# Gating and transposing the first row during attention, and two output-weight blocks with their low parts outside the weight ring

### Which function is being tuned?

```python
y = jnp.concatenate([y_a, y_b, y_c, y_d], axis=-1) * jax.nn.silu(g_lat)
x_new = layer_norm(alpha * x + gate[:, None] * (y @ w_out), ln_g, ln_b)
if not ctx_out:            # layer 1 makes no context rows
    return x_new, None
...
yc = jnp.concatenate([yc_a, yc_b, yc_c, yc_d], axis=-1) * jax.nn.silu(g_ctx)
cx_new = layer_norm(alpha * cx + gate_c * (yc @ w_out), ln_g, ln_b)
```

### Which lines change?

Silu and gating of rows 0 to 2 (ScalarE) and 0 to 1 (VectorE) are put into the last steps of the attention loop, behind a wait for the gate rows; the norms of the heads take one more step in every third iteration, and what is left of them is finished two iterations before the end. TensorE transposes row 0 before the barrier. Behind the barrier the engines take the half rows of row 0 and the first weight blocks in turn; the dummy matmuls of `keep_going` are 10 in one place instead of 12 and 3 in two. In layer 1 blocks 0 and 1 have their low parts written into two rows of `yt_lo` that layer 1 doesn't use, so that their ring slots are free once they are split (`ring.add(..., True)`), and the high part of block 7 has a place of its own.

```diff
--- before.py
+++ after.py
@@ -160,16 +160,20 @@
     return ap.rearrange("p (n s h) -> p n s h", s=2, h=h)
 
 
+
+MOVED = {(0, 0): (), (0, 1): (), (1, 0): (0, 1), (1, 1): ()}
+
+
 def later_ada(l):
 
     return [(l, 4), (l, 5)] + [(l + 1, n) for n in range(6)]
 
 
 def list_weights(ring, a):
-    def rows(key, w, c0, n, per=2):
+    def rows(key, w, c0, n, per=2, moved=()):
         v = w.rearrange("(k p) n -> p k n", p=P)
         for i in range(KT // per):
-            ring.add(key + (i,), v[:, per * i:per * i + per, c0:c0 + n], (per, n))
+            ring.add(key + (i,), v[:, per * i:per * i + per, c0:c0 + n], (per, n), i in moved)
 
     def cols(key, w, c0, split=False):
         v = w.rearrange("(k p) n -> p k n", p=P)
@@ -198,7 +202,7 @@
             for l_, n in later_ada(l):
                 rows(("ada", l_, n), a["w_ada"][l_], 512 * n, 512)
         for n in range(2):
-            rows(("out%d" % n, l), a["w_out"][l], 512 * n, 512)
+            rows(("out%d" % n, l), a["w_out"][l], 512 * n, 512, 2, MOVED[l, n])
     w = a["w_in_2"][0]
     for i, c in enumerate(FM2[2:]):
         cols(("fm", i + 2), w, c)
@@ -238,8 +242,12 @@
         base = ctx.enter_context(nc.sbuf_tensor("arena", [P, ARENA], F32))
         arena_at = nc.sbuf_base - 4 * ARENA
 
+        made = {}
+
         def part(start, n):
-            return nc.alloc_sbuf_tensor_at(f"part_{start}_{n}", [P, n], F32R, offset=arena_at + 4 * start)[:]
+            if (start, n) not in made:
+                made[start, n] = nc.alloc_sbuf_tensor_at(f"part_{start}_{n}", [P, n], F32R, offset=arena_at + 4 * start)[:]
+            return made[start, n]
 
         def parts(start, count, n):
             return [part(start + i * n, n) for i in range(count)]
@@ -346,7 +354,7 @@
         OUT_AT = ([R_WORK.start + i * SLOT for i in (7, 8, 9)] + [R_QK.start + 6 * SLOT] + [R_TMP.start + i * SLOT for i in (0, 1)] +
                   [R_WORK.start + i * SLOT for i in (7, 8)],
                   [R_WORK.start + i * SLOT for i in (4, 5, 7)] + [R_WORK.start + 8 * SLOT + P] + [R_QK.start + i * SLOT for i in (4, 5, 6)] +
-                  [R_WORK.start + 8 * SLOT + P])
+                  [R_V.start + 3 * SLOT])
         out_places = {place: part(place, SLOT) for place in sorted(set(OUT_AT[0] + OUT_AT[1]))}
 
         xn_t = R_HT.cut_at(0, KT * SEQ).rearrange("p (k t) -> p k t", k=KT)
@@ -705,7 +713,8 @@
         def out_parts(l, j):
 
             n = ring.number(*out_key(l, j))
-            return [ap.rearrange("p (k n) -> p k n", k=2) for ap in (out_places[OUT_AT[l][j]], ring_lo_2[n % N_SLOTS])]
+            lo = yt_lo[LT + j % 4] if j % 4 in MOVED[l, j // 4] else ring_lo_2[n % N_SLOTS]
+            return [ap.rearrange("p (k n) -> p k n", k=2) for ap in (out_places[OUT_AT[l][j]], lo)]
 
         def out_place_left(l, j):
 
@@ -1036,8 +1045,6 @@
                     b = 4 + (2 * m + half) % 4
                     open_bank(b)
                     if half == 0:
-                        if m == 0:
-                            keep_going(b, 12)
                         pe.wait_ge(*gy_dve.at("y", l, m))
                     transposes(gated[:, m, half * 512:half * 512 + 512], 4, b).then_inc(turn_done(("y", l, m, half)), 1)
                     bank_free(b, [y_dve.at("y", l, m, half)])
@@ -1071,12 +1078,13 @@
             def layer_end(l):
 
                 last_q = last_q_of(l)
-                turn_y(l, 0)
+                for half in range(2):
+                    bank_free(4 + half, [y_dve.at("y", l, 0, half)])
                 for m in range(last_q):
                     amid = 4 if m == 0 else 2
                     open_bank(m % 4)
                     if m == 0:
-                        keep_going(m, 3)
+                        keep_going(m, 10)
                     out_tile(l, 0, m, range(amid))
                     if m + 1 < last_q:
                         turn_y(l, m + 1)
@@ -1107,6 +1115,7 @@
                     alongside(scan(l, t), 14, beside, beside_steps(l, t))
                     stage_end(1 + 3 * l + t)
                 alongside(attend(l), len(attention_steps(l)) + 4, gate_and_ada(l), 4 * last_q_of(l) + (16 if l < DEPTH - 1 else 0))
+                turn_y(l, 0)
                 stage_end(3 + 3 * l)
                 layer_end(l)
 
@@ -1599,17 +1608,20 @@
                         read_turned(l, i - 2, turns[1:], banks)
                     if 0 <= i - 3 < len(steps_) and steps_[i - 3][2] == last_e(steps_[i - 3][0]):
                         read_heads(l, i - 3)
+                    if l < 2 and len(steps_) - 1 <= i < len(steps_) + 2:
+                        gate_y(l, i - len(steps_) + 1)
                     yield True
 
             def gate_y(l, m):
+                act.wait_ge(*gate_act.at("row", "g0", l, m))
+                act.wait_ge(*gate_act.at("row", "g1", l, m))
                 act.activation(gated[:, m, :], gated[:, m, :], ACT.Silu).then_inc(gy_act(("silu", l, m)), 1)
 
-            def turn_y(l, m):
-
-                for half in range(2):
-                    act.wait_ge(*turn_done.at("y", l, m, half))
-                    copy(yt_hi[:, 4 * half:4 * half + 4, m * P:(m + 1) * P],
-                         bank(4 + (2 * m + half) % 4).rearrange("p (j n) -> p j n", n=P)).then_inc(y_act(("y", l, m, half)), 1)
+            def turn_half(l, m, half):
+
+                act.wait_ge(*turn_done.at("y", l, m, half))
+                copy(yt_hi[:, 4 * half:4 * half + 4, m * P:(m + 1) * P],
+                     bank(4 + (2 * m + half) % 4).rearrange("p (j n) -> p j n", n=P)).then_inc(y_act(("y", l, m, half)), 1)
 
             def split_out(l, j):
 
@@ -1625,16 +1637,15 @@
 
             def layer_end(l):
                 last_q = last_q_of(l)
-                gate_y(l, 0)
-                split_out(l, 0)
-                gate_y(l, 1)
-                turn_y(l, 0)
-                for j in range(1, 4):
-                    split_out(l, j)
-                gate_y(l, 2)
+                for half in range(2):
+                    turn_half(l, 0, half)
+                    split_out(l, half)
+                split_out(l, 2)
+                split_out(l, 3)
                 for m in range(last_q):
                     if m + 1 < last_q:
-                        turn_y(l, m + 1)
+                        turn_half(l, m + 1, 0)
+                        turn_half(l, m + 1, 1)
                     if m + 3 < last_q:
                         gate_y(l, m + 3)
                     if m < (2 if l < DEPTH - 1 else 1):
@@ -2214,28 +2225,31 @@
                         settle(l, i - 1)
                     if 0 <= i - 2 < len(steps_):
                         read_turned(l, i - 2, [x for x in turns_of(l, i - 2) if not by_act(steps_[i - 2][0], *x)], banks)
+                    if todo is not None and i == len(steps_) + 1:
+                        run(todo)
+                    if l < 2 and i >= len(steps_) + 2:
+                        gate_y(l, i - len(steps_) - 2)
                     if 0 <= i - 4 < len(steps_) and steps_[i - 4][2] == last_e(steps_[i - 4][0]):
                         place_heads(l, i - 4, banks)
                         if steps_[i - 4][0] == "c" and steps_[i - 4][1] == last_q_of(l) - 1:
                             todo = chores()
                     if todo is not None:
                         next(todo, None)
+                        if i % 3 == 0:
+                            next(todo, None)
                     yield True
-                if todo is not None:
-                    run(todo)
 
             def gate_y(l, m):
                 dve.wait_ge(*gy_act.at("silu", l, m))
+                dve.wait_ge(*norm_dve.now())
                 dve.tensor_tensor(gated[:, m, 0:256], gated[:, m, 0:256], o_a[:, m, :], ALU.mult).then_inc(gy_dve(), 1)
                 dve.tensor_tensor(gated[:, m, 256:D], gated[:, m, 256:D], o_bcd[:, m, :], ALU.mult).then_inc(gy_dve(("y", l, m)), 1)
 
-            def turn_y(l, m):
-
-                for half in range(2):
-                    at = (2 * m + half) % 4
-                    dve.wait_ge(*y_act.at("y", l, m, half))
-                    dve.tensor_tensor(yt_lo[m][:, half * 512:half * 512 + 512].rearrange("p (j n) -> p j n", n=P), bank(4 + at).rearrange("p (j n) -> p j n", n=P),
-                                      yt_hi[:, 4 * half:4 * half + 4, m * P:(m + 1) * P].bitcast(F32), ALU.subtract).then_inc(y_dve(("y", l, m, half)), 1)
+            def turn_half(l, m, half):
+
+                dve.wait_ge(*y_act.at("y", l, m, half))
+                dve.tensor_tensor(yt_lo[m][:, half * 512:half * 512 + 512].rearrange("p (j n) -> p j n", n=P), bank(4 + (2 * m + half) % 4).rearrange("p (j n) -> p j n", n=P),
+                                  yt_hi[:, 4 * half:4 * half + 4, m * P:(m + 1) * P].bitcast(F32), ALU.subtract).then_inc(y_dve(("y", l, m, half)), 1)
 
             def split_out(l, j):
 
@@ -2273,16 +2287,15 @@
 
             def layer_end(l):
                 last_q = last_q_of(l)
-                gate_y(l, 0)
```

(13 more changed lines are left out.)

### What does the profiler show before the change?

How to read it: one execution, slowest core, us unless ns; L and a number is a source line. 1 busy time by engine, 2 the same in 40 slices (tenths; PEclk the granted TensorE clock), 3 DMA queues, 4 the chain that set the end, 5 groups by cost and what they waited for, 6 DMA issues and landing times.

```text
span 2178.5 us, 27173 instructions
## 1 busy us (share of the span) xinstructions
PE 2037.0 (94%) x10400; PEld 1436.7 (66%) x10400; DVE 1154.0 (53%) x2484; ACT 782.6 (36%) x1671; POOL 54.3 (2%) x96
## 2 busy tenths in 40 slices
PE   6989999999889989998998879999999999999999
PEld 2565465555457655564565767885788878888887
DVE  1655136555667847135666677967444435333333
ACT  2132123555452323133564433336322224222222
POOL 2000000000010000000000200000000000000000
PEclk9999999999999999999999989998999999999999
DMA  9111020001363211221000333230233332333331
GB/s 296 34 54 39 25 63 20 20 1 56 139 212 75 68 49 40 62 63 39 1 1 20 98 81 87 87 82 8 78 97 97 97 95 61 97 97 89 99 96 65
DMA packets 152688, 157.32 MB, mean 72 GB/s; under 512 B 5677, under 2 KB 114385, under 8 KB 152561
## 3 DMA queue, kind: packets, MB, share of 16 engines
q1 hardware_dynamic: 146672, 137.91, 20.9%
q0 software_dynamic: 5888, 17.68, 2.8%
HBM read 151.37 MB, written 4.19 MB: 71 GB/s over the span
## 4 chain that ended last, share of the span: by engine, by line
PE 75%; DVE 16%; ACT 5%; issue 2%; DMA 1%; POOL 0%; ACTq 0%; DVEq 0%; POOLq 0%
PE psum L778 11%; PE psum L1271 10%; PE psum L1273 10%; PE psum L1272 10%; PE psum L964 6%; PE psum L806 5%; PE psum L790 5%; PE psum L979 3%; PE psum L998 3%; PE psum L739 2%; DVE arena L2416 2%; DVE stats L2130 1%; ACT arena L1385 1%; PE psum L752 1%; PE psum L824 1%
## 5 line engine op out<-in xcount | busy, mean ns | idle before, releaser
L1385 ACT ACTIVATE arena<-psum 128x384 f32<-128x384 f32 (+5 forms) x510 | 199.6, 420 | 612.3 <-PE psum L739 171.2
L1271 PE MATMUL psum<-part,part 128*128 128x512 f32 x992 | 387.7, 391 | 5.2 <-DVE part L2531 2.7
L1273 PE MATMUL psum<-part,part 128*128 128x512 f32 x992 | 387.5, 391 | 0.0
L1272 PE MATMUL psum<-part,part 128*128 128x512 f32 x992 | 387.3, 390 | 0.0
L778 PE MATMUL psum<-arena 128*128 128x512 f32 (+1 forms) x960 | 319.2, 488 | 0.8 <-ACTq L1388 0.8
L1385 ACT ACTIVATE part<-arena 128x1024 fp32r<-128x1024 f32 (+1 forms) x214 | 190.7, 924 | 228.0 <-PE psum L1273 150.0
L2531 DVE TENSOR_TENSOR part<-arena,part 128x1024 fp32r<-128x1024 f32 x112 | 137.1, 1225 | 252.2 <-ACT part L1385 252.2
L778 PEld LDWEIGHTS psum<-arena 128*128 128x128 f32 x960 | 178.7, 190 | 120.5 <-issue 105.4
L1271 PEld LDWEIGHTS psum<-part,part 128*128 128x128 f32 x992 | 186.6, 188 | 45.7 <-DVE part L2531 3.1
L2130 DVE TENSOR_REDUCE stats<-psum 128x1 f32<-128x768 f32 (+6 forms) x208 | 138.9, 708 | 142.9 <-PE psum L964 141.4
L1272 PEld LDWEIGHTS psum<-part,part 128*128 128x128 f32 x992 | 186.7, 188 | 39.3
(11 more groups left out here) (279 smaller groups left out, 2403.6 us busy)
## 6 DMA issues: line engine op xcount, KB each, us to landing
arena<-in_w_in SPq DMA_DIRECT2D x75, 512.0 KB, 4.2
arena<-in_w_mlp SPq DMA_DIRECT2D x64, 512.0 KB, 3.8
arena<-in_w_ada SPq DMA_DIRECT2D x48, 512.0 KB, 5.6
arena<-in_w_gate SPq DMA_DIRECT2D x32, 512.0 KB, 4.0
arena<-in_w_out SPq DMA_DIRECT2D x24, 512.0 KB, 3.8
arena<-in_w_in SPq DMA_DIRECT2D x16, 256.0 KB, 3.6
arena<-in_w_branch SPq DMA_DIRECT2D x8, 512.0 KB, 3.7
arena<-in_x POOLq DMA_DIRECT2D x4, 512.0 KB, 9.0
```

What stands on the lines that cost most here:

```text
L1271: pe.matmul(dst, lo, x_hi_, start=first, stop=False)
L1272: pe.matmul(dst, hi, x_lo_, start=False, stop=False)
L1273: return pe.matmul(dst, hi, x_hi_, start=False, stop=last)
L1385: return act.activation(dst, src, ACT.Copy)
```

### How fast was the old version?

| | |
|---|---|
| time, median of 3 runs (lowest, highest) | 2195.57 us (2190.20, 2201.93) |
| the profiled execution: its own time, its span | 2180.31 us, 2178.5 us |
| busy: TensorE, VectorE, ScalarE | 94%, 53%, 36% of the span |
| chain of waits, by engine | TensorE 75%, VectorE 16%, ScalarE 5% |
| from 1205.0 to 1223.6 us (end of attention, layer 1) | granted clock 0.82, DMA 163 GB/s |
| from 1223.6 to 1248.0 us (first half of the products) | granted clock 1.00, DMA 59 GB/s |
| from 1248.0 to 1262.7 us | granted clock 0.77, DMA engines 95% busy, 212 GB/s |
| last of the second block's tables (`c_cmp_valid`), issue to landing | 10.3 us |

### What was predicted before the run?

Beyond matmuls, bound by engine hand-overs at both layer ends and late weights in layer 1. About 4.5 us (early gating, net) plus 8 (weights) plus 2 (clock) made 14.5 us less: 2181 us, range 2170 to 2192.

### Did it help?

Change in run time: -0.46%.

The changed kernel takes 2184.48 us (median of 15 runs, 2176.15 to 2191.96), the kernel before 2195.57 us (15 runs, 2188.26 to 2201.93). The ratio is 0.9954, with a 95% interval of 0.9939 to 0.9969: 0.46% of 2195.57 us is 10.1 us, between 6.8 and 13.4.

What follows compares the result with a forecast made beforehand.

Steps and rivals of the forecast that it cites:

- head start: Behind both stage ends: row 0 gated and transposed earlier gives 1.9 us in layer 0, 4.6 in layer 1, about 4.5 net.
- 12.3 us wait: Layer 1's end: TensorE, done with the first half at 1247.99, waits 12.3 us for output weights; the change ends this.
- the price of the weights' wait: Layer 1, second half's rows on VectorE: start at about 1254 instead of 1265.65, 11.5 us earlier, 3.6 of it head start.
- the 8 us: Layer 1's end: gain in the rows' start beyond the head start, 8 us, bounds 5 and 13 us.
- the next wait: Layer 1, VectorE's masking of the mixing weights: meets tables issued until 1249.69 before, now some 5 us earlier.
- Less traffic: Layer 1's end: the small tables GpSimd issues, starting some 5 us earlier, would find less DMA traffic; no size of its own.
- Two microseconds for the clock: Layer 1's end: about 2 us gained because the clock no longer falls in the wait for output weights.
- 0.9 us net: Layer 0's end: 1.9 us gained behind the barrier, less 1 us for Silus and their table load ahead of it.
- The other side: Both attention tails 4 us later, masking waits for tables until 1262: 2198 us; slower by over 0.5% had chance 0.06.

### Why was the prediction partly right?

**The direction held, and the gain came mainly from where the forecast had it.** The forecast was 14.5 us less (2181 us), from three things: a head start by gating and transposing row 0 before the barrier (the stage end, told by the first dummy matmul behind it), the end of what it took for a 12.3 us wait of TensorE for output weights in layer 1, and a faster clock there. Measured were 10.1 us less (6.8 to 13.4), which is 0.46%, just inside the band within 0.5% to which the forecast gave a chance of 0.28. The main cause is layer 1's end: from its barrier to the next block's first split product the kernel before needs 91.7 us, the changed one 82.3 us, 9.4 us less. Layer 0 adds nothing that can be told.

**The step that failed is the price of the weights' wait.** The forecast was that VectorE would start the second half's rows 11.5 us earlier, 8 us of it beyond the head start. They start 9.4 us earlier (40.4 instead of 49.7 us behind the barrier), of which 5.0 us is the head start, as the last tile of the first half shows (29.8 instead of 34.8 us). So the wait for weights gave 4.3 us. Two things were wrong with the 8 us.

The first is a reading. The 12.3 us are the last weight block's time from issue to landing. When it was issued, at 1247.99, TensorE had not finished: it multiplied on until 1253.4, and its idle time behind that was 6.7 us.

The second is the next wait. That the second block's small tables would be met next, which VectorE needs for masking the mixing weights, was foreseen; when they land was not. Before, the last of them landed 44.1 us behind the barrier, 0.3 us ahead of the last weights. With the change it lands at 39.5 us, 4.6 us earlier, where rows at the forecast time needed some 7 us (an estimate: rows at 38.1 us, less the 0.9 us of the masking). GpSimd issues them one after the other for 11.7 us, from the last gated row on. With the gating early and the low parts left in the ring, this began 17.1 us behind the barrier instead of 22.2, the 5 us that were forecast. With both parts it began at 18.7 us: VectorE's first row then waits 3.08 us for the norm's table `ln_b`, which lands 12.0 us after its issue instead of 9.7, while the output weights that the ring now lets through load at the same time. The last small table took 9.2 us to land, little less than the 10.3 us before, beside the next weights, which also start earlier now, with the DMA engines 98% busy. "Less traffic" was wrong: the traffic moved along. No run changed the traffic alone, so that it is what makes the loads late is argued from these rows, and not shown.

Put back one at a time, the parts show it. With the gating early but the low parts in the ring as before, the kernel takes 2185.55 us (ratio 0.9974), the last output weights take 11.6 us from issue to landing with TensorE idle for 6.9 us, and the rows start at 44.0 us. With blocks 0 and 1's low parts out of the ring and the gating as before, it takes 2185.92 us (ratio 0.9958), the weights come in time, and VectorE idles for 3.35 us until the last table lands. With both, the idle time is 5.4 us: part of what each gains is lost to the tables. With the masking of the mixing weights put behind the first row, the idle time is gone, and the next block starts 2.7 us earlier still (79.6 instead of 82.3 us).

The Trainium skill, "DMA: Bandwidth & Descriptors", section "Issuing engines are not separate DMA queues", says that transfers started by different engines run on the same 16 DMA engines and interleave. The trace agrees: GpSimd's tables and the weights of the other queue share the stretch of 98% busy engines, and 62 KB take 9.2 us there.

**Two microseconds for the clock did not come as a gain of their own.** Behind the first row of the second half VectorE's chain sets the pace: from that row to the next block's first product it is 41.9 us before and after. A faster TensorE buys nothing there. Ahead of that row the clock did rise, from 0.50 to 1.00: the row's last six products took 2.97 us before, and would take about 1.3 us less at the changed kernel's 0.50 us for the first and 0.23 us for each of the others (an estimate). But that row now waits for the tables, so this is part of the 4.3 us at most.

**Layer 0 was forecast to give 0.9 us net, and gave between -1.3 and 0.8.** Behind the barrier the forecast was close: the second block starts 4.6 us behind it (4.9 estimated, 6.8 before). But with the low parts moved alone, which changes nothing in layer 0, it was 8.4 us, as the dummy matmuls took 4.57 instead of 2.94 us: one execution's 6.8 is no fixed price. What the change costs ahead of the barrier was taken for 1 us and is 3.1 us: from the attention weights' last exponential to the barrier it takes 10.6 us in both executions without early gating and 13.8 us in all three with it. Silu's table load (1.28 us) and the first Silu (1.06 us) now stand ahead of a copy that TensorE waits for, 1.40 us, and the granted clock of that stretch falls from 1.00 to 0.74 (between its two levels, 1.2 and 2.4 GHz). Which part of the 3.1 us is Silu, VectorE's gating or the clock was not separated. From the last exponential to the first row of layer 0's second half it is 63.6 and 65.3 us without, 64.5 to 64.8 us with early gating: the work moved, and the end did not. In layer 1, where 1 us was forecast as well, the same tail is 14.7 us in both executions without early gating, and 15.3, 15.3 and 13.6 us with it.

The Trainium skill, "ScalarE: Activation LUTs", section "What ACT_TABLE_LOAD costs", gives 1283 ns for the load, as the trace shows (1.28 us), and about 2.66 us for a switch together with a drain; here the Silu starts 1.30 us after the load does, and the measurement decides.

**The other side did not come.** It was to be slower if both tails lost 4 us and the tables landed as late as before: one tail did lose 3.1 us, but the tables landed 39.5 us behind the barrier, and the masking before was at 46.6 us.

### What carries over to other kernels?

When a wait that stands last is removed, list what else the engine behind it waits for, and where each of these starts: a load that is issued behind the work which got faster moves only by what that work gained, and meets the same traffic. Work that is moved ahead of a barrier is free only on engines that idle there; ahead of a barrier, an operation on ScalarE between two copies that TensorE needs can cost as much as it saves behind it. A DMA line in a chain of waits is the load's whole time; what an engine loses by it is that engine's own idle time. Compare parts alone and together: 5.7 and 7.5 us that make only 9.4 together are a sign that a third wait stands behind them, and moving what waits there shows it.

### What did the runs show of the hardware?

Layer 1's attention, from its first score product to the barrier, took 188.3 us in the trace of before and 197.2 us in that of the kernel with only the low parts moved, with the same instructions on every engine; the granted clock was 0.96 and 0.91. This is nearly as large as the whole change, so a single profile can't tell it, and two profiles have to be compared within stages. With early gating, which adds a few instructions to it, the same stretch took 198.1, 195.6 and 191.0 us at 0.90, 0.91 and 0.95; whether early gating costs anything there beyond the tail is not shown.

In layer 0's tail the clock fell to 0.74 in each of the three executions with early gating and stayed at 1.00 in both without, though TensorE's first wait there was only 1.40 us long. Behind that wait, from one group of transposes to the head products that follow (645.03 to 650.44 us), TensorE took 5.4 us, against 3.4 us in the kernel before (635.25 to 638.64 us).

The 512 KB of `ln_b`, issued behind layer 1's barrier, landed after 9.7 us in both executions in which the output weights came late, and after 11.2 to 13.1 us in the three in which they loaded beside it.
